# Lower halves of two weight units moved from VectorE to GpSimd

**Trace summary.** One profiled execution on the slowest core, in us unless ns is written; L12 is line 12 of the kernel. 1 busy time (PEld: TensorE's weight loads), 2 busy tenths in 40 slices (PEclk: granted clock), 3 DMA queues, 4 the chain that ended last, 5 costly groups with the idle time before them and its releaser, 6 DMA issues.

```text
span 1536.0 us, 31114 instructions
## 1 busy us (share of the span) xinstructions
PE 1491.2 (97%) x12204; PEld 872.2 (57%) x12204; DVE 1151.2 (75%) x2262; ACT 634.5 (41%) x1905; POOL 7.1 (0%) x17
## 2 busy tenths in 40 slices
PE   4789999999999999999999999999999999999997
PEld 3455556566555656655565665556566555656653
DVE  1889877777887777788777778877777887777775
ACT  2735443444444344344434434443443434344343
POOL 1000000000000000000000000000000000000000
PEclk9889999999999999999999999999999999999999
DMA  9982333323233332323333232333323243432334
GB/s 318 302 219 67 89 84 93 81 67 86 58 91 80 92 84 65 89 53 92 79 92 85 65 89 51 92 79 92 89 61 89 51 92 79 92 90 63 68 49 102
DMA packets 305388, 144.53 MB, mean 94 GB/s; under 512 B 266769, under 2 KB 291690, under 8 KB 305354
## 3 DMA queue, kind: packets, MB, share of 16 engines
q1 hardware_dynamic: 304768, 143.92, 38.8%
q10 hardware_dynamic: 586, 0.15, 0.0%
HBM read 63.08 MB, written 17.56 MB: 53 GB/s over the span
## 4 chain that ended last, share of the span: by engine, by line
PE 92%; DVE 4%; DMA 1%; ACT 1%; issue 1%; SPq 0%; ACTq 0%; DVEq 0%
PE bank L487 59%; PE pairP L487 20%; PE pairQ L549 2%; PE pairQ L674 2%; PE pairQ L566 2%; PE pairQ L554 1%; PE pairQ L576 1%; DMA w_hi<-in_w_ada 1%; PE bank L500 1%; PE bank L717 1%; PE bank L652 1%; PE bank L684 1%; DMA hT<-pair_tok 1%; PE bank L680 0%; DVE etmp L1469 0%
## 5 line engine op out<-in xcount | busy, mean ns | idle before, releaser
L487 PE MATMUL bank<-w_hi,hT 128*128 128x512 f16 (+1 forms) x2576 | 719.5, 360 | 7.8 <-DVE w_lo L1236 7.8
L487 PE MATMUL bank<-w_lo,hT 128*128 128x512 f16 (+2 forms) x1288 | 462.9, 359 | 0.0
L487 PEld LDWEIGHTS bank<-w_hi,hT 128*128 128x128 f16 x2576 | 252.5, 98 | 255.3 <-issue 10.1
L487 PE MATMUL pairP<-wo,late 128*128 128x512 f16 x1488 | 326.6, 379 | 0.0
L487 PEld LDWEIGHTS pairP<-wo,late 128*128 128x128 f16 x1488 | 143.0, 98 | 170.4
L487 PE MATMUL bank<-hT,w_hi 128*128 128x128 f16 (+1 forms) x2112 | 182.0, 221 | 10.3 <-DVE k_tok L1518 5.8
L487 PEld LDWEIGHTS bank<-w_lo,hT 128*128 128x128 f16 (+1 forms) x1288 | 126.3, 98 | 114.6 <-issue 0.8
L487 PE MATMUL bank<-hT,w_lo 128*128 128x128 f16 (+1 forms) x1056 | 179.9, 221 | 0.0
L487 PEld LDWEIGHTS bank<-hT,w_hi 128*128 128x128 f16 x2112 | 164.3, 99 | 18.7 <-issue 6.7
L1361 DVE SCALAR_TENSOR_TENSOR gates<-pairQ,o_r,gates 128x128 f32<-128x128 f32 x124 | 34.9, 345 | 109.0 <-ACT o_r L900 109.0
L1079 ACT ACTIVATE late<-pairQ,m_neg 128x128 f32<-128x128 f32 (+1 forms) x256 | 89.6, 376 | 58.9 <-DVE m_neg L1495 58.9
(11 more groups left out here) (300 smaller groups left out, 1939.4 us busy)
## 6 DMA issues: line engine op xcount, KB each, us to landing
x_in<-in_x_prompt SPq DMA_DIRECT2D x32, 512.0 KB, 3.5
x_res<-in_x_prompt SPq DMA_DIRECT2D x32, 512.0 KB, 4.2
out<-stage SPq DMA_DIRECT2D x32, 512.0 KB, 3.1
wo<-in_w_in SPq DMA_DIRECT2D x8, 1024.0 KB, 11.4
w_hi<-in_w_ada SPq DMA_DIRECT2D x4, 1024.0 KB, 9.1
w_lo<-in_w_ada SPq DMA_DIRECT2D x4, 1024.0 KB, 12.6
wo<-in_w_ada SPq DMA_DIRECT2D x4, 1024.0 KB, 7.3
late<-pair_tok SPq DMA_TRANSPOSE x160, 3.2
```

The costliest lines, as they stand in the source:

```text
L487: last = pe.matmul(out, a(c, i), b(c, j), start=(c == 0 and n == 0), stop=(c == KC - 1 and n == 2))
```

**Starting point.**

| what | value |
|---|---|
| median of 3 runs (lowest to highest) | 1537.49 us (1537.09 to 1538.28) |
| profiled execution, its own time | 1537.71 us |
| profiled execution, span | 1536.0 us |
| busy share of the span: TensorE (PE) | 97% |
| VectorE (DVE) | 75% |
| ScalarE (ACT) | 41% |
| GpSimd (POOL) | 0% (7.1 us) |
| chain of waits that ended last, share of PE | 92% |

**Reference program.**

```
shift, scale, gate = split(silu(c) @ w_ada + b_ada)
h    = rmsnorm(x, g_pre) * (1 + scale) + shift
proj = h @ w_in                      # 1024 x 2832: gq gk gv gg ga sq sk sv sg
o_gla = rmsnorm(gated_linear_attention(gq, gk, gv, ga)) * silu(gg)
o_swa = sliding_window_attention(rope(sq), rope(sk), sv, sinks) * silu(sg)
y    = x + gate * rmsnorm(concat(o_gla, o_swa) @ w_out)
```

**Change tried.** GpSimd gets units 8 and 10. [...] The waits that counted VectorE's lower halves are divided between the two engines' semaphores. Three semaphores of ScalarE's steps (`z_abs`, `z_e`, `z_l`) are merged into one that counts by threes.

```diff
+POOL_UNITS = (8, 10)
+def vector_splits(units):
+    return units - sum(1 for i in POOL_UNITS if i < units)
+def pool_splits(units):
+    return sum(1 for i in POOL_UNITS if i < units)
...
                     if c.first:
-                        pe.wait_ge(w_split, in_units_before[col])
+                        pe.wait_ge(w_split, vector_splits(in_units_before[col]))
+                        if pool_splits(in_units_before[col]):
+                            pe.wait_ge(sem["pool_lo"], pool_splits(in_units_before[col]))
...
-                    split_lo([("in", 7), ("in", 8)])
+                    split_lo([("in", 7)])
...
                 if c.first:
-                    split_lo([("in", 10), ("in", 11)])
+                    split_lo([("in", 11)])
...
+            def split_lo(n, i):
+                slot = UNITS[unit_number("in", i)][2]
+                col, _, w = IN_UNITS[i]
+                rows = slots[slot][:, 0:KC * w].rearrange("p (c n) -> p c n", c=KC)
+                pool.wait_ge(w_half, split_number("in", i) + 1)
+                pool.tensor_tensor(rows, rows, w_scale[:, :].unsqueeze(2).to_broadcast([P, KC, w]), ALU.mult)\
+                    .then_inc(sem["pool_scaled"], 1)
+                pool.wait_ge(sem["pool_scaled"], n + 2)
+                pool.tensor_tensor(w_lo[:, :, col:col + w], rows, w_hi[:, :, col:col + w], ALU.subtract)\
+                    .then_inc(sem["pool_lo"], 1)
...
             norm_x(0, 0)
+            pool.wait_ge(sem["pool_scaled"], 1)
+            for n, i in enumerate(POOL_UNITS):
+                split_lo(n, i)
```

More of the change, by code:

```diff
@@ L212, in hybrid_layer @@
         eps = sb("eps", [P, 1])
+        w_scale = sb("w_scale", [P, 1])
         ln_scale = sb("ln_scale", [P, 1])
@@ L260, in hybrid_layer @@
                      "ka_prev k_ev cache_hi cache_lo vc_hi vc_lo turn rope_m "
-                     "rope vb_lo v_keys z_abs z_e z_l la_d scan bc_d fac_d fac_e e_pos e_neg qk_d gla_sc at_hi "
+                     "rope vb_lo v_keys pool_scaled pool_lo z_steps la_d scan bc_d fac_d fac_e e_pos e_neg qk_d gla_sc at_hi "
                      "at_d a_masked v_hi s_upd o_sq o_lnd o_rs mix_gla mix_swa smax m_pos m_neg sink_d p_exp den "
@@ L307, in load_unit @@
                 elif before:
-                    sp.wait_ge(w_split, split_number(*before[-1][:2]) + 1)
+                    if before[-1][1] in POOL_UNITS:
+                        sp.wait_ge(sem["pool_lo"], pool_splits(before[-1][1] + 1))
+                    else:
+                        sp.wait_ge(w_split, vector_splits(before[-1][1] + 1))
                 if kind == "ada":
@@ L318, in load_out_gla @@
                 sp.wait_ge(sem["mod_mm"], 3)
-                sp.wait_ge(w_split, len(IN_UNITS))
+                sp.wait_ge(w_split, vector_splits(len(IN_UNITS)))
+                sp.wait_ge(sem["pool_lo"], len(POOL_UNITS))
                 for i in range(GH):
@@ L700, in program @@
                     if c.second:
-                        pe.wait_ge(w_split, len(IN_UNITS) + OUT_UNITS)
+                        pe.wait_ge(w_split, vector_splits(len(IN_UNITS)) + OUT_UNITS)
                     for n in range(2):
@@ L924, in split_hi @@
                         else:
-                            act.wait_ge(w_split, len(IN_UNITS) + max(i - 1, 0))
+                            act.wait_ge(w_split, vector_splits(len(IN_UNITS)) + max(i - 1, 0))
                         act.wait_ge(out_loaded[i // 2], 32 if i < GH else 64)
@@ L1041, in program @@
                     act.wait_ge(sem["o_mm"], t)
[L1042 to L1046, removed]
+                act.activation(lsp[:, :, :], z_ch, ACT.Abs).then_inc(sem["z_steps"], 1)
+                act.wait_ge(sem["z_steps"], 3 * t + 1)
+                act.activation(lsp[:, :, :], lsp[:, :, :], ACT.Exp, scale=-1.0).then_inc(sem["z_steps"], 1)
+                act.wait_ge(sem["z_steps"], 3 * t + 2)
+                act.activation(lsp[:, :, :], lsp[:, :, :], ACT.Ln, bias=1.0).then_inc(sem["z_steps"], 1)
                 if c.second:
@@ L1118, in sample @@
                 act.wait_ge(sem["o_mm"], t)
[L1119 to L1123, removed]
+                act.activation(lsp[:, :, c0], z_ch[:, :, c0], ACT.Abs).then_inc(sem["z_steps"], 1)
+                act.wait_ge(sem["z_steps"], 3 * t + 1)
+                act.activation(lsp[:, :, c0], lsp[:, :, c0], ACT.Exp, scale=-1.0).then_inc(sem["z_steps"], 1)
+                act.wait_ge(sem["z_steps"], 3 * t + 2)
+                act.activation(lsp[:, :, c0], lsp[:, :, c0], ACT.Ln, bias=1.0).then_inc(sem["z_steps"], 1)
                 act.wait_ge(sem["bc_d"], t + 1)
@@ L1229, in split_lo @@
                         if i == OUT_UNITS - 1:
-                            dve.wait_ge(w_split, len(IN_UNITS) + i)
+                            dve.wait_ge(w_split, vector_splits(len(IN_UNITS)) + i)
                         dve.scalar_tensor_tensor(wo[:, WO_LO[i], :], out_rows[i], gnorm[:, 1:2] if i < GH else WSCALE, wo[:, WO_HI[i], :],
@@ L1415, in program @@
                                          ALU.mult, ALU.subtract).then_inc(sem["v_ev"], 1)
-                dve.wait_ge(sem["z_l"], t + 1)
+                dve.wait_ge(sem["z_steps"], 3 * t + 3)
                 if c.prev:
@@ L1693, in _ @@
             pool.memset(ident[:, :], 0.0).then_inc(sem["ident_z"], 1)
+            pool.memset(w_scale[:, :], WSCALE).then_inc(sem["pool_scaled"], 1)
             pool.memset(c_silu, 0.0).then_inc(sem["c_zero"], 1)
```

**Estimate beforehand.** The first tile, paced by VectorE, was taken to bound the gain: VectorE's chain 3.3 us and sg's end 3.1 us earlier agreed on 3 us. A slower subtraction left 2.4 us as likeliest, hence 1535.1 us, range 1533.6 to 1537.9.

**Outcome.** Change in run time: +0.62%.

| what | before | after |
|---|---|---|
| median, us (4 runs each) | 1537.29 (1536.93 to 1538.28) | 1547.84 (1545.34 to 1548.52) |
| ratio to before, 95% interval | | 1.0062 (1.0047 to 1.0076) |
| span of the profiled execution, us | 1536.0 | 1546.0 |
| first product of the second tile, us from the start | 94.38 | 103.60 |

The kernel became slower by 10.6 us, outside the forecast range. Of the 10.0 us by which the span grew, 9.22 us are there when the second tile begins.

What follows compares the result with a forecast made beforehand.

Steps and rivals of the forecast that it cites:

- VectorE's chain would end 3.3 us earlier: First tile, behind unit 11: VectorE loses two operations of 2.29 us, rope moves into idle, so its chain ends 3.3 us earlier.
- the forecast's 3.1 us: First tile, TensorE: the sg projection was to end at about 81.2 us instead of 84.27, 3.1 us earlier.
- The way to the other side: First tile: VectorE and GpSimd slow each other, unit 10 ready at 82.6, 1541.2 us; slower by over 0.2% had chance 0.10.
- The sizes of GpSimd's work: First tile, units 8 and 10: a GpSimd product of 2048 elements takes about 3.75 us, a unit 7.5 us.
- The clock: First tile: the longer wait now stands before gg, so sg should run in 5.35 us instead of 7.3 us.

**Why the prediction was wrong.**

The forecast was 1535.1 us (1533.6 to 1537.9), a gain of 2.4 us; the kernel took 1547.84 us, 10.6 us more than before. The forecast came from the first tile, where TensorE waits for the lower halves ahead of its last projection, that of the gate sg.

**The main cause.** GpSimd's product and subtraction read SBUF, and while one of them runs, VectorE's operations with two inputs in SBUF, and its float16 copies, stand still until it has ended. In the first tile of the changed kernel two copies took 4.08 and 3.55 us instead of 0.21 and 0.23, and a subtraction 4.57 instead of 0.69, each ending within 0.6 us after an operation of GpSimd. The lower half of unit 9 was held too, 3.90 us instead of 2.28, which used up what taking away unit 8's had given. The three are 11.07 us more on VectorE, less the 2.29 us of unit 10's lower half: 8.78 us, and the projection of sg, which waits for VectorE's last lower half, began 8.81 us later. With VectorE making all the lower halves as before, and GpSimd running two products and two subtractions of that size into a buffer that nobody reads, the kernel took 1551.18 us beside 1538.09: nothing waited for GpSimd, and the loss was there. With GpSimd writing zeros for 12 us into that buffer instead, and reading nothing, it took 1539.31 us, no change that could be told.

**The step that failed: VectorE's chain would end 3.3 us earlier.** The prediction took the two operations of 2.29 us away and left the durations of all others as they stood, as if the two engines worked without touching each other. In the changed kernel sg, which waits for that chain, began 8.8 us later instead. What was left out is the price of GpSimd's reading beside VectorE. The relief itself came out near the forecast's 3.1 us, but in part by luck: with GpSimd only writing zeros and signalling, the kernel took 1534.9 us beside 1538.09, 3.2 us less. There the chain ended 3.9 us earlier (72.90 against 76.79 us), VectorE came to the scores 4.4 us earlier, and 1.2 us were lost again behind that, where ScalarE waited 1.24 us for a DMA, of which the prediction says nothing.

**The way to the other side named the cause, but priced it on the wrong engine.** The prediction named the two engines slowing each other as the strongest way to a loss, put it at 1541.2 us (slower by over 0.2% had a chance of 0.10), and priced it as GpSimd's operations growing to 5.5 us each and TensorE waiting for unit 10. In the trace GpSimd's operations took 3.60, 6.00, 3.60 and 4.06 us; unit 10 was ready at 77.70, not 82.6. The delay sat on VectorE: behind a copy held from 66.00 to 70.08 the next began only at 70.10, and by then GpSimd's next operation (from 69.96) held that one too, until 73.65.

**The trace of the kernel before had it.** GpSimd does one multiplication late in the kernel, and one VectorE operation stands beside it. Timeline of the kernel before, around 1441 us, and the same line of VectorE at 97.55 us, where GpSimd is idle:

```profile
97.55 0.69 DVE L1538 TENSOR_TENSOR gates<-gates,rden 128x512 f32<-128x512 f32 x1
...
1441.33 1.89 POOL L1714 TENSOR_TENSOR late<-x_in,x_r 128x1024 f32<-128x1024 f32 x1 [1425.21 <-DVE pair_tok L1529]
...
1441.60 2.17 DVE L1538 TENSOR_TENSOR gates<-gates,rden 128x512 f32<-128x512 f32 x1
```

0.69 us became 2.17: held from 1441.60 until GpSimd's end at 1443.22, and then its own time. The prediction took GpSimd's speed from this same line's other run (1.892 us, at 14.23 us, with no VectorE operation beside it) and didn't use this row.

The Trainium skill states this rule on the page "SBUF — State Buffer", section "Who interferes with whom": a VectorE instruction with two SBUF inputs contends with a GpSimd instruction that reads SBUF, not with one that only writes, and the one that comes second is blocked for the whole instruction. This case agrees: 4.57 us for 0.69 beside GpSimd's subtraction, 0.23 us for 0.24 beside its memsets (two operations of 2 and 4 elements, behind a held copy, were recorded longer there, at 0.80 and 0.87 us).

**The sizes of GpSimd's work.** 3.75 us were estimated for an operation of 2048 elements; the product took 3.60, the subtraction 4.06 where nothing held it, so a unit costs 7.7 us instead of 7.5. By these lengths, without any hold, unit 10 would have been ready at about 75.7 us (an estimate: 60.33 + 2 x 7.66), 1.2 us before sg began in the kernel before. No run has GpSimd reading without holding VectorE, so how much gain this would have left isn't shown. The Trainium skill, on the page "GPSIMD Engine Reference", section "Elementwise — side-by-side cycle accounting", gives 4.5 us for an addition of 2048 float32 elements. Neither operation here is that addition (one has a broadcast input, the other a float16 one), and both were faster, 3.60 and 4.06 us.

**The clock.** The prediction let sg run at full pace, in 5.35 us, because its wait would be short. It took 7.73 us after a wait of 8.43, at a mean granted clock of 0.66. With GpSimd only writing it still took 6.86 us (73.00 to 79.86) after 3.15 us of idle: there the granted clock was 1.00 (2.4 GHz) in the wait, 0.50 (1.2 GHz) from 74 to 76 us and 1.00 again from 77. So a shorter wait did not bring the 5.35 us. Against the kernel before, where sg took 7.33 us, the clock cost 0.4 us, a small part of the loss.

Of the loss 0.8 us comes behind the first tile (10.0 us of the span, 9.22 at the start of the second); its cause is open.

**What to carry to other kernels.**

Before work is moved from VectorE to GpSimd, go through VectorE's operations of that stretch and mark those with two SBUF inputs and the float16 copies: each can cost the rest of the GpSimd instruction beside it, and what VectorE does next comes later by as much. Three held operations cost 11.07 us here, two relieved ones were worth 3.2. By these runs, work for GpSimd belongs beside VectorE operations that read one input from PSUM, beside a VectorE that idles, or in operations that only write. Cutting GpSimd's instructions short shifted the wait from VectorE to GpSimd: with eight pieces for each the kernel took 1551.45 us, against 1547.84 uncut.

**What the runs showed of the hardware.**

- The hold is mutual and goes by whole instructions: a VectorE copy of 0.21 us took 4.08 beside a GpSimd operation of 4 us, and 0.63 beside one of 256 elements; GpSimd's subtraction took 6.00 instead of 4.06 behind a VectorE operation of 2.3 us.
- At the end of a GpSimd instruction one or two waiting instructions of VectorE get through, and then GpSimd's next one holds the following: two copies in a row took 4.08 and 3.55 us; with GpSimd working into a buffer that nobody reads, a held multiplication and one more (0.23 us) got through, and the third took 4.09.
- VectorE operations with one input in PSUM and one in SBUF weren't held (0.68 and 0.41 us, as usual, beside GpSimd's subtraction).
- Beside GpSimd's memsets of 1 us VectorE's multiplication with two SBUF inputs is free (0.23 us), and the float16 copy is held (0.73 us for 0.21). A float32 copy of 4 elements and the tiny operations behind it are recorded longer (0.73 to 0.94 us for 0.16), without delay to what follows.
